# A third seven-product unit in two wide groups of a two-block transformer kernel

**Profiler page.** How to read it: one execution, slowest core, us unless ns; L and a number is a source line. 1 busy time by engine, 2 the same in 40 slices (tenths; PEclk the granted TensorE clock), 3 DMA queues, 4 the chain that set the end, 5 groups by cost and what they waited for, 6 DMA issues and landing times.

```text
span 2038.5 us, 25810 instructions
## 1 busy us (share of the span) xinstructions
PE 2029.9 (100%) x10324; PEld 1728.8 (85%) x10324; DVE 1589.4 (78%) x1949; ACT 1028.4 (50%) x1029; POOL 16.0 (1%) x34
## 2 busy tenths in 40 slices
PE   9999999999999999999999999999999999999999
PEld 7888888888888888888888888888888888888887
DVE  5778586779775777678988987888886778987776
ACT  6555353455654555565545554454554434444642
POOL 0000000000000000000000000000000000000000
PEclk9999999999999999999999999999999999999999
DMA  9666656446566675465655666565567554554462
GB/s 328 215 200 206 186 182 213 168 159 206 185 210 229 232 258 190 152 215 166 207 195 183 201 206 200 173 206 181 190 213 243 185 179 140 191 172 151 139 248 104
DMA packets 255335, 397.95 MB, mean 195 GB/s; under 512 B 18944, under 2 KB 166448, under 8 KB 253552
## 3 DMA queue, kind: packets, MB, share of 16 engines
q1 hardware_dynamic: 251088, 375.28, 56.0%
q0 software_dynamic: 3408, 18.92, 2.5%
q10 hardware_dynamic: 720, 2.11, 0.3%
HBM read 392.09 MB, written 4.19 MB: 194 GB/s over the span
## 4 chain that ended last, share of the span: by engine, by line
PE 93%; DVE 2%; DMA 2%; ACT 1%; issue 1%; SPq 0%; DVEq 0%; ACTq 0%
PE ps L747 85%; PE pm L747 7%; DMA raw<-in_w_in 2%; PE pm L750 1%; DVE wl L1956 1%; ACT wh L1339 1%; DVE cv L1964 0%; DVE ybT L1964 0%; DVE vs L1956 0%; DVE up L2141 0%; DVE uT L2141 0%; ACT junk L1359 0%; DVE xt L1964 0%; ACT L1339 0%; ACT cv L1339 0%
## 5 line engine op out<-in xcount | busy, mean ns | idle before, releaser
L1956 DVE TENSOR_TENSOR wl<-raw,wh 128x2048 fp32r<-128x2048 f32 (+2 forms) x384 | 781.6, 2054 | 194.6 <-ACT wh L1339 149.4
L1339 ACT ACTIVATE wh<-raw 128x2048 fp32r<-128x2048 f32 (+1 forms) x357 | 664.3, 1874 | 331.8 <-PE ps L747 275.1
L747 PE MATMUL ps<-xt,wh 128*128 128x512 f32 (+2 forms) x2224 | 518.3, 389 | 0.3 <-ACT wh L1339 0.2
L747 PEld LDWEIGHTS ps<-xt,wh 128*128 128x128 f32 (+1 forms) x2224 | 410.2, 188 | 82.9 <-ACT wh L1339 0.7
L747 PE MATMUL ps<-wh,xt 128*128 128x512 f32 x1888 | 459.4, 391 | 1.4 <-ACT wh L1339 1.3
L747 PEld LDWEIGHTS ps<-wh,xt 128*128 128x128 f32 x1888 | 351.9, 188 | 75.1 <-issue 1.5
L747 PEld LDWEIGHTS ps<-xt,wl 128*128 128x128 f32 x2192 | 272.8, 192 | 5.7
L747 PE MATMUL ps<-xt,wl 128*128 128x256 f32 x2192 | 274.7, 283 | 0.0
L747 PE MATMUL ps<-wl,xt 128*128 128x512 f32 x944 | 242.2, 389 | 0.4 <-DVE wl L1956 0.4
L747 PEld LDWEIGHTS ps<-wl,xt 128*128 128x128 f32 x944 | 176.9, 188 | 38.2 <-DVE wl L1956 1.6
L1339 ACT ACTIVATE cv<-up,vt 128x256 f32<-128x256 f32 x88 | 52.5, 601 | 221.1 <-DVE up L1956 221.1
(11 more groups left out here) (512 smaller groups left out, 1868.4 us busy)
## 6 DMA issues: line engine op xcount, KB each, us to landing
raw<-in_w_in SPq DMA_DIRECT2D x146, 1024.0 KB, 5.1
raw<-in_ffn_w_up SPq DMA_DIRECT2D x84, 1024.0 KB, 5.2
raw<-in_ffn_w_down SPq DMA_DIRECT2D x43, 1024.0 KB, 5.1
raw<-in_w_out SPq DMA_DIRECT2D x32, 1024.0 KB, 5.1
raw<-in_w_proj_b SPq DMA_DIRECT2D x16, 1024.0 KB, 5.1
raw<-in_w_proj_a SPq DMA_DIRECT2D x8, 1024.0 KB, 5.2
raw<-in_xa_wk SPq DMA_DIRECT2D x4, 1024.0 KB, 5.8
raw<-in_xa_wq SPq DMA_DIRECT2D x4, 1024.0 KB, 5.1
```

Of the source, the lines that this page charges most:

```text
L747: return p.matmul(out, l, r, start=start, stop=stop, skip_group_check=share)
L1339: return a.activation(out, in_, func, bias=bias, scale=scale)
L1956: return v.tensor_tensor(out, a, b, op)
```

**Timings so far.**

| | us |
|---|---|
| median of three runs | 2039.89 |
| the profiled execution | 2040.56 |
| its span, first to last instruction | 2038.5 |
| TensorE busy in the span | 2029.9 |
| VectorE busy | 1589.4 |
| ScalarE busy | 1028.4 |

**Reference program.**

```python
def token_mixer(h, w_in, ..., w_proj_a, w_proj_b, w_out):
    z = h @ w_in
    z_sg, q, k, v, og, g_lr, m_a, m_b = jnp.split(z, idx, axis=-1)
    ...
    o = gla_chunked(...)
    o = rmsnorm(o, gla_norm_g) * jax.nn.silu(og.reshape(B, S, GLA_HEADS, GLA_HEAD_V))
    y_b = o.reshape(B, S, GLA_DV)
    merged = jax.nn.sigmoid(m_a) * (y_a @ w_proj_a) + jax.nn.sigmoid(m_b) * (y_b @ w_proj_b)
    return merged @ w_out
```

**Change tried.** Unit 1 becomes a seven-product unit in mb0 and in ww0. For ww0 a third set of activation sums is made from `merged`, in pb2's last unit; the two others keep their places.

```diff
     for i in range(2):
-        add("mb%d" % i, w_in, KC, [(10256 + 1024 * i, 1024)], "wide", "h1", chunk=2, seven=(3, 5))
+        add("mb%d" % i, w_in, KC, [(10256 + 1024 * i, 1024)], "wide", "h1", chunk=2, seven=(1, 3, 5)[i:])
...
-    ... ("pb3", 0.5): ["mg_forms0"], ("pb3", 3): ["mg_forms1"], ...
+    ... ("pb2", 3): ["mg_forms0"], ("pb3", 0.5): ["mg_forms1"], ("pb3", 3): ["mg_forms2"], ...
...
-PAIRS = {"h1": (1, 3, 5), "mg": (3, 5), "ac": SEVEN}
+PAIRS = {"h1": (1, 3, 5), "mg": (1, 3, 5), "ac": SEVEN}
...
-            "mg_forms0": lambda: mg_forms(0), "mg_forms1": lambda: mg_forms(1), "ww0_sums": ...
+            "mg_forms0": lambda: mg_forms(0), "mg_forms1": lambda: mg_forms(1), "mg_forms2": lambda: mg_forms(2), "ww0_sums": ...
```

More of the change, by code:

```diff
@@ L1837, in scalar_program @@
             "vw0_sums": lambda: dw_sums("vw0"),
-            "mg_forms0": lambda: mg_forms(0), "mg_forms1": lambda: mg_forms(1), "ww0_sums": lambda: dw_sums("ww0"),
+            "mg_forms0": lambda: mg_forms(0), "mg_forms1": lambda: mg_forms(1), "mg_forms2": lambda: mg_forms(2), "ww0_sums": lambda: dw_sums("ww0"),
             "og0_sums": lambda: dw_sums("og0"), "og1_sums": lambda: dw_sums("og1"), "h1_forms0": lambda: h1_forms(0),
```

**Forecast.** TensorE, busy 2029.9 of 2038.5 us, was taken to bound the kernel. Terms -0.1 (mb0) + 4.5 (ww0) + 1.6 (clock) = +6.0 us on the median 2039.9 gave 2045.9 us, range 2043.2 to 2047.6.

**Outcome.**

| | before | changed |
|---|---|---|
| median, us | 2039.89 | 2046.02 |
| lowest to highest of seven runs, us | 2039.64 to 2040.57 | 2044.89 to 2046.85 |
| profiled execution / its span, us | 2040.56 / 2038.5 | 2046.85 / 2045.1 |
| mean granted clock of TensorE, all runs | 1.000 | 0.998 or 0.999 |

A forecast was written before the change was run, and what follows sets the result against it.

The forecast's parts named there:

- A unit is worth 0.67 us: In mb0 and ww0: each unit changed to seven products saves 0.67 us, the two 1.34 us at most.
- The wait in ww0: Ahead of ww0's unit 1: TensorE waits 5.3 us for banks filled by mg_turn3's transposes; ww0 4.5 us longer.
- The clock: Behind ww0's wait: TensorE's clock may drop to half, costing 1.6 us, with ends 0 and 2.8.
- The rival in which the clock holds: At ww0: the wait comes but the clock stays full; 4.4 us left, 2044.3 us; chance 0.30.
- mb0: -0.1 us: Second sigmoid projection: 0.67 us saved, 0.5 to 0.6 lost waiting for unit 3's differences; ends -0.7 and +0.5.
- the third rival: From mb0 on: VectorE's 5 us lag lasts, such waits come three or four times; +2 us more, 2048; chance 0.12.
- The sums: Third set of activation sums in pb2's last unit: costs nothing as long as VectorE's idle time is there.
- The short wait: At ww0: copies come as early as before, wait 2.6 us, sum +1.7, 2041.6 us; chance 0.08.
- The sum: Whole kernel: mb0, ww0 and clock terms give +6.0 us on the median, 2045.9 us, slower by 0.29%.

The follow-up runs named there:

- e6: Against the changed kernel: mg_turn3's copies moved ahead of unit 2's split, and its two banks waited for only at their first products; 2039.08 us.
- e8: e6 with mb0's two gates moved on VectorE behind the differences of units 3 and 5; 2038.51 us.
- e2: Against the kernel before: unit 1 a seven-product unit in ww0 alone, with the third set of activation sums; mb0 as before; 2046.23 us.
- e3: Against the changed kernel: 20 products, later overwritten, put into the wait ahead of ww0's unit 1; 2044.04 us.
- e4: Against the changed kernel: the two side banks that mg_turn3's transposes fill are waited for only at their first products in ww0's unit 1; 2040.62 us.
- e5: Against the changed kernel: on ScalarE and VectorE mg_turn3's copies moved right behind unit 1's differences, ahead of unit 2's split; 2041.77 us.
- e1: Against the kernel before: unit 1 a seven-product unit in mb0 alone; ww0 and merged's activation sums as before; 2039.6 us.
- e7: Against the kernel before: third set of activation sums made but not used; mb0 and ww0 keep seven-product units 3 and 5; 2039.89 us.

**Why the prediction was right.**

**A unit is worth 0.67 us.** Right: 0.68 in ww0 (e6) and 0.69 in mb0 (e8), wherever the waits are gone.

**The wait in ww0: 5.3 us, net 4.5.** Right in mechanism and nearly in size: 5.0, and 4.2 net, by 5.94 - 1.72 in the changed kernel's trace, 6.60 - 2.38 in e2's and 4.18 in e3's. The predicted chain stands row by row in the trace, and e4 and e5 show each of its two halves by itself. The term was 0.3 too large because the chain began earlier than I put it: the differences start at 687.61, which less the 0.54 us by which this execution's TensorE was already late at ww0 is 687.07, not 687.40. In mb0 I had counted that unit 1's own low parts are 0.47 us shorter; in ww0 I had not, and there they stand right ahead of pb3's additions. They take 1.82 us from 683.11 now, and took 2.28 from 682.54 in the kernel before:

```profile
682.54 2.28 DVE L1956 TENSOR_TENSOR wl<-raw,wh 128x2048 fp32r<-128x2048 f32 x1
```

**The clock: 1.6 us, between 0 and 2.8.** Right: 1.7 and 2.4 in two traces, 2.0 by e3's median. The rival in which the clock holds is refuted for this kernel: each of the changed kernel's seven runs shows 0.998 or 0.999. What the Trainium skill says in "TensorE: Matmul & The Clock Gate" (The HAM clock gate), that a gap between bursts of matmuls brings the half clock back, this case's trace bears out: 0.52 granted from 697.20 to 700.70, behind a wait of 5 us. By it the clock would have cost what I had as the upper end, 2.8; the measured 1.7 to 2.4 stayed under it.

That end was itself read too high. I had set the 24 warm-up products against transposes, which stand 0.10 us apart. Product by product, the trace of the kernel before has the warm-up products 0.213 apart up to 5.70 us and 0.11 apart behind it, so the start cost 2.3 us. In the changed kernel's trace they go over to 0.11 at 4.41 already, and the start cost 1.7:

```profile
1.05 4.54 PE L747 MATMUL pm<-ones 128*128 128x128 f32 x24 [1.05 <-DVE ones L3297]
```

So the half clock costs at the start what it costs behind the wait in ww0, and there too the cost differs between executions of the same instructions. A view of these first microseconds prints a granted clock of 1.00, but the trace's record of the clock has its first entry only at 5.76 us (4.44 in the changed kernel's), so the pace alone shows the level there.

**mb0: -0.1 us.** The saving in full, and 0.4 us lost in unit 3 ahead of the low part of the differences, as named (0.5 to 0.6 expected): -0.26. That VectorE's lag by the gates is the cause, e8 shows: with the gates elsewhere there is no such gap, and mb0 wins 0.69.

**What I had not named: mb1's transposes.** I let VectorE catch up in unit 5. It doesn't quite: in mb1, 24 us on, it adds a block at 551.00 that it added at 550.46 before, ScalarE's copies of the first transposes come at 554.76 instead of 554.23, and the second lot of transposes waits for their banks (TensorE):

```profile
556.82 2.82 PE L750 MATMUL pm<-cst,o 128*128 128x128 f32 x16
559.40 3.92 PE L747 MATMUL ps<-wh,xt 128*128 128x512 f32 x16
```

From start to start these transposes took 2.58 us, where they took 2.15 in the kernel before: +0.43. This is the third rival, VectorE staying behind, in small: one late step instead of three or four, and e6 still has some of it where e8 has none. With it mb0's change comes to about +0.2 in this execution, not -0.1; it does not decide anything. e1 shows that in the median the two together cost nothing.

**The sums: 0.** Right, by e7.

**The short wait** (2041.6 by 2.6 us) did not happen, but e5 makes nearly that case by hand: with the copies early unit 1 starts 2.3 us late (2.0 of idle time), and the seven runs with a full clock have a median of 2041.4.

**The sum.** In the profiled executions, +5.94 in ww0, -0.26 and +0.43 around mb0, 0.4 at the start ahead of mb0, where neither kernel's program differs: 6.5 of the 6.6 us of the span. In the medians, 6.1 against 6.0 predicted. That it came within 0.1 us is in part luck: the wait was put 0.3 too large and the clock 0.1 to 0.8 too small, and the two make up for each other.

**What to carry to other kernels.**

When work is taken off the engine that is always busy, look at what that work was covering: here 0.67 us of products were saved, and the reordering uncovered a chain of copies that 5 us of products had hidden. A wait for several buffers belongs at the first use of each, not at the start of the unit, and the copies that free a buffer belong ahead of work that is needed later; either alone took back most of the loss, and only both let the saving show. A gap on TensorE can cost more than its length, so count the half clock behind it: here 5.0 us of wait cost some 2 us more in every run, 2.0 us cost 1.3 more in four runs of eleven, and 1.3 us cost nothing more in eleven.

**What the runs showed of the hardware that was not expected.**

- A wait of 2.0 us, behind 1.0 us of transposes, cost the clock in four of e5's eleven runs by their mean clock (0.999), and some 1.3 us in each. At the end of the kernel before 3.6 us of rest had shown nothing, and from that I had thought so short a gap safe. e4's 1.3 us never lost it in eleven runs.
- The moment at which the clock falls isn't tied to the start of the gap. In the changed kernel's trace the engine rested from 692.49 and the clock fell at about 697.3, when the products began again; in e2's it rested from 691.22 and the clock fell at 694.0, within the rest, with the same instructions around both. So the same wait costs 1.7 us in one execution and 2.4 in another. What sets the moment stays open.
- Half clock during work lasted 3.4 us in the one trace (697.3 to 700.8) and 4.8 in the other (695.98 to 700.8). Both times the full clock came back in the middle of unit 1, with products standing one behind the other.
